# Gathered expert rows: one indirect transfer per tile or two

**Trace summary.** The page is one execution under the profiler, slowest core; times in us unless marked ns, Lnnn a source line. Parts: engine busy times, 40 slices in busy tenths (PEclk is TensorE's granted clock), DMA queues, the critical chain, the costliest instruction groups (busy, mean ns, idle before and its releaser), DMA issues.

```text
span 2634.0 us, 36933 instructions
## 1 busy us (share of the span) xinstructions
PE 2520.0 (96%) x15410; PEld 2105.2 (80%) x15410; DVE 1347.4 (51%) x2632; ACT 418.5 (16%) x1206; POOL 236.3 (9%) x256
## 2 busy tenths in 40 slices
PE   6999999999998899999999999889999999999998
PEld 5557999999998765699999999878666677776665
DVE  3743887888754285188887885435400010541001
ACT  2121121110111122022211111112100000420000
POOL 0000113121211000002222221100000000000000
PEclk9999999999999999999999999999999999889999
DMA  5312799999999532169999999983244342003442
GB/s 197 112 64 105 284 370 394 393 405 421 418 421 421 222 124 96 65 226 396 355 418 397 413 418 418 421 324 129 92 148 159 144 160 97 1 1 128 159 145 94
DMA packets 88086, 642.18 MB, mean 244 GB/s; under 512 B 11723, under 2 KB 14258, under 8 KB 15486
## 3 DMA queue, kind: packets, MB, share of 16 engines
q1 hardware_dynamic: 55580, 420.85, 41.1%
q0 software_dynamic: 31360, 218.33, 20.3%
q10 hardware_dynamic: 994, 0.82, 0.1%
HBM read 638.69 MB, written 1.06 MB: 243 GB/s over the span
## 4 chain that ended last, share of the span: by engine, by line
PE 64%; DMA 20%; DVE 10%; issue 4%; ACT 1%; DVEq 0%; SPq 0%; POOL 0%; POOLq 0%; PEldq 0%; ACTq 0%
DMA arena<-in_expert_rows,choice_by_pair 20%; PE bank L755 13%; PE bank L506 9%; PE bank L520 8%; PE bank L528 8%; PE bank L471 4%; DVE arena L1619 3%; PE bank L483 3%; PE bank L780 3%; PE bank L887 2%; PE bank L433 1%; DVE arena L1606 1%; DVE weight_ring L1724 1%; PE bank L769 1%; PE bank L936 1%
## 5 line engine op out<-in xcount | busy, mean ns | idle before, releaser
L780 PE MATMUL bank<-arena,weight_ring 128*128 128x152 f32 x4096 | 551.1, 294 | 24.0 <-DMA weight_ring<-in_experts 23.6
L780 PEld LDWEIGHTS bank<-arena,weight_ring 128*128 128x128 f32 x4096 | 532.9, 190 | 37.6 <-DMA weight_ring<-in_experts 34.0
L755 PE MATMUL bank<-hidden_T,weight_ring 128*128 128x152 f32 x4096 | 542.0, 294 | 11.5 <-ACT arena L1125 11.5
L755 PEld LDWEIGHTS bank<-hidden_T,weight_ring 128*128 128x128 f32 x4096 | 532.8, 190 | 13.6 <-issue 13.5
L1606 DVE CUSTOM_DVE_ANT_0 arena<-arena 128x1024 f32<-128x1024 f32 x208 | 254.2, 1222 | 238.5 <-DMA arena<-in_expert_rows,choice_by_pair 238.1
L1001 POOL DMA_INDIRECT arena<-in_expert_rows,choice_by_pair x208 | 209.4, 1007 | 853.0 <-DVE arena L1619 804.4
L1619 DVE SCALAR_TENSOR_TENSOR arena<-arena,pair_weights 128x1024 f32<-128x1024 f32 x202 | 258.6, 1280 | 0.2
L506 PE MATMUL bank<-hidden_T,weight_ring 128*128 128x256 f32 (+1 forms) x1088 | 242.0, 383 | 14.1 <-DMA weight_ring<-in_dense_h 7.5
L506 PEld LDWEIGHTS bank<-hidden_T,weight_ring 128*128 128x128 f32 (+1 forms) x1088 | 202.9, 188 | 47.7 <-issue 9.0
L520 PEld LDWEIGHTS bank<-hidden_T,weight_ring 128*128 128x128 f32 x1024 | 194.6, 190 | 52.9 <-issue 29.7
L1764 DVE TENSOR_TENSOR weight_ring<-weight_ring 128x256 f32<-128x256 f32 x64 | 27.2, 426 | 409.1 <-ACT weight_ring L1184 409.1
(11 more groups left out here) (331 smaller groups left out, 2069.3 us busy)
## 6 DMA issues: line engine op xcount, KB each, us to landing
weight_ring<-in_experts SPq DMA_DIRECT2D x256, 1024.0 KB
weight_ring<-in_mlp SPq DMA_DIRECT2D x64, 1024.0 KB
weight_ring<-in_dense_h SPq DMA_DIRECT2D x22, 2048.0 KB, 7.8
weight_ring<-in_dense_nsa SPq DMA_DIRECT2D x9, 2048.0 KB, 7.7
weight_ring<-in_dense_rg SPq DMA_DIRECT2D x7, 2048.0 KB, 7.7
arena<-in_expert_rows,choice_by_pair POOLq DMA_INDIRECT x208
arena<-distance_bias_scratch SPq DMA_DIRECT2D x2, 768.0 KB, 5.9
residual<-in_x SPq DMA_DIRECT2D x1, 1024.0 KB
```

Source lines behind the costliest of these rows:

```text
L755: last = mm(bank[s % 2][:, 0:DT_TOK], w[:, k * P:(k + 1) * P], HT[:, k, 0:DT_TOK], start=k == 0, stop=k == KD - 1)
L780: last = mm(bank[4 + k // 2][:, (k % 2) * DT_TOK:(k % 2 + 1) * DT_TOK], w[:, k * P:(k + 1) * P], HACT[:, s, :], start=s == 0 and k % 2 == ...
```

**Timings so far.**

| what | us |
|---|---|
| median of 3 runs | 2637.81 |
| the profiled execution | 2635.89 |
| its span, first to last instruction | 2634.0 |
| PE busy | 2520.0 (96%) |
| DVE busy | 1347.4 (51%) |
| POOL busy | 236.3 (9%) |
| software queue (gathers), share of 16 engines | 20.3%, 218.33 MB |
| hardware queue, share of 16 engines | 41.1%, 420.85 MB |

**Task.**

```python
def peer_ffn(x, w_query, sub_keys, down, up):
    ...                                  # per token: 8 heads, the 16 best of 128 x 128 experts each
    def expert_block(args):
        xb, ib, gb = args
        a = jnp.einsum('thkd,td->thk', down[ib], xb).astype(jnp.float32)
        c = (gb * jax.nn.gelu(a)).astype(up.dtype)
        return jnp.einsum('thk,thkd->td', c, up[ib]).astype(x.dtype)
```

**Patch.** The table `expert_rows` is divided into `down_rows` and `up_rows`, each with rows of 4 KB. POOL issues two indirect transfers per tile, 208 for each layer instead of 104. The down half of a buffer is refilled when `pair_dot` says that the dot of tile j - 4 is done, the up half when `pair_added` says that its accumulation is done. Each half has its own semaphores: `dot(j)` waits for the down rows alone, `weigh(j)` for the up rows too. The bytes, the arithmetic and all other transfers stay the same.

```diff
-        pair_loaded = [ctx.enter_context(nc.semaphore(f"pair_loaded{i}")) for i in range(GBUF)]
+        down_loaded = [ctx.enter_context(nc.semaphore(f"down_loaded{i}")) for i in range(GBUF)]
+        up_loaded = [ctx.enter_context(nc.semaphore(f"up_loaded{i}")) for i in range(GBUF)]
...
+                    chosen = bass.IndirectOffsetOnAxis(ap=picked[:, 0, j:j + 1].bitcast(U32), axis=0)
                     if j >= GBUF:
 
+                        pool.wait_ge(S["pair_dot"], j - GBUF + 1)
+                    pool.indirect_dma_start(PAIR[:, j % GBUF, 0:D], None, I["down_rows"], chosen).then_inc(down_loaded[j % GBUF], 16)
+                    if j >= GBUF:
+
                         pool.wait_ge(S["pair_added"], j - GBUF + 1)
-                    pool.indirect_dma_start(PAIR[:, j % GBUF, :], None, I["expert_rows"],
-                                            bass.IndirectOffsetOnAxis(ap=picked[:, 0, j:j + 1].bitcast(U32), axis=0)).then_inc(
-                                                pair_loaded[j % GBUF], 16)
+                    pool.indirect_dma_start(PAIR[:, j % GBUF, D:2 * D], None, I["up_rows"], chosen).then_inc(up_loaded[j % GBUF], 16)
...
                 def dot(j):
...
-                    dve.wait_ge(pair_loaded[j % GBUF], 16 * (n + j // GBUF + 1))
+                    dve.wait_ge(down_loaded[j % GBUF], 16 * (n + j // GBUF + 1))
...
                 def weigh(j):
 
+                    n = len(range(j % GBUF, TILES, GBUF)) * l
+                    dve.wait_ge(up_loaded[j % GBUF], 16 * (n + j // GBUF + 1))
                     dve.wait_ge(S["pair_weight"], j + 1)
...
-    m["expert_rows"] = np.concatenate([a["peer_down"].reshape(-1, D), a["peer_up"].reshape(-1, D)], 1)
+    m["down_rows"], m["up_rows"] = a["peer_down"].reshape(-1, D), a["peer_up"].reshape(-1, D)
```

**Effect.** The kernel now needs 1.1% more time.

The changed kernel took 2661.68 us, the median of four runs (2659.8 to 2665.35). The kernel before took 2636.84 in the runs beside it (2628.29 to 2643.39). The medians differ by 24.8 us, 0.94%; the ratio on record is 1.0106, with a 95% interval of 1.0086 to 1.0127. The forecast was 2684, 47 us slower. The profiled execution took 2659.8 us around a span of 2657.7. Direction and mechanism came out; the size was half.

What follows compares the result with a forecast made beforehand. It took all transfer time ahead of the last gather's landing as the bound. 12.5 + 12.3 - 1.2 - 1.3 = 22.3 us a layer, 44.6 for two, 47.2 with the clock, gave 2683, stated as 2684; range 2642 to 2702.

Steps and rivals of the forecast that it cites:

- Turns by row: In the last stretch, engines alternate queues by row, so 8 KB step rows get ahead of 4 KB gather rows.
- part two: Before the fold, three steps and the next section's 2 MB block go ahead of the last gathers: +12.3 us a layer.
- Turns by byte: Rival on queue sharing in the last stretch: only the row price counts, +20 us, 2657 us; chance 0.24.
- Part one: Gathers in the full stretch: 4 KB rows cost 0.137 us more per tile, 91 tiles, +12.5 us a layer.
- Part three: Half buffers handed back separately: -1.2 us a layer in the slack, -1.3 us between last landing and fold.
- barely covers it: In the last few tiles, a tile's 2.63 us of transfer was said to barely cover POOL's two issues, 2.54 us.
- the fifth rival: POOL's two issues a tile become the bound in the last stretch, up to 1 us a tile: 2700 us; chance 0.05.
- Part four: At the fold, layer 0 also pays for the lowered clock after PE's idle time: +2.6 us once.
- free rows: Rival on gathers: 4 KB rows cost no more per byte than 8 KB rows, 2660 us; chance 0.12.

Runs made afterwards that it cites:

- equal_rows: The changed kernel with each expert step loaded in two transfers of 4 KB rows, like the gathers; 2661.13 us, ratio 1.0100 to the kernel before.
- blocks_wait: The changed kernel with SP waiting for the layer's last accumulation before issuing the next section's weight blocks; 2653.05 us, ratio 1.0073 to the kernel before.
- whole_handback: The changed kernel with the down half also refilled only after the tile's accumulation; 2667.35 us, ratio 1.0118 to the kernel before.
- before_late_fold: The kernel before with only the fold moved, from s = NKEYS - 8 to NKEYS - 2; 2624.41 us, ratio 0.9964 to the kernel before.
- late_fold: blocks_wait with the fold moved from s = NKEYS - 8 to NKEYS - 2; 2627.50 us, ratio 0.9968 to the kernel before.
- late_halves: late_fold with half transfers only for a layer's last 12 or last 8 tiles, the others fetched whole; 2625.73 and 2624.98 us.
- before_4k_steps: The kernel before, gathers still in 8 KB rows, with each expert step loaded in two transfers of 4 KB rows; 2679.16 us, ratio 1.0185.

**Why the prediction was half right.**

**Turns by row, the mechanism: right.** Steps and gathers shared 1 to 1 with equal rows (before, equal_rows), 2 to 1 with the gathers' rows halved, 1 to 2 with the steps' halved. That is what the Trainium skill ("DMA: Bandwidth & Descriptors", section "Queues, rings and completion order") says of packet boundaries, and 7.53 us for two steps and one tile agrees with it. No waits for steps, dots 6.3 us apart (forecast 6.5), 35.8 us at the fold, the block issued at 845.51: each sign that part two named is there. Turns by byte had 0.24, and fell.

**Part two, the size: 12.3 forecast, 9.4 measured.** I counted three steps and a block as wholly moved ahead, 5.24 MB, and that term was too large. The queues show 3.95 MB in layer 0 and 3.23 in layer 1: 9.4 and 7.7 us at 421 GB/s. By these bytes, part of steps 125 to 127 had already landed before the last gather in the kernel before. blocks_wait gives the block alone 4.3 us, for 4.8.

**Part one, the row price: the step that failed.** I took 0.137 us a tile from the output store's 399 GB/s, the only row with 4 KB rows. Three readings give half of it, the second of them with a mix of one tile and one step taken for the whole stretch. The software queue's share went from 20.3% of 2634.0 to 20.7% of 2657.7, 15.4 us over 208 tiles: 0.074 (0.062 to 0.087 by the rounding of the shares). The row on the page:

```profile
q0 software_dynamic: 61312, 218.35, 20.7%
```

415 GB/s in place of 421 makes a mix of one tile and one step, 2.10 MB, 0.07 longer. equal_rows has 0.073. So 91 x 0.073 is 6.6 us a layer, not 12.5. The Trainium skill ("DMA: Bandwidth & Descriptors", section "Bandwidth"), with about 3 cycles a packet, gave 0.03 us as an estimate, which was too small; the measurement decides. The line through three sizes was drawn with a write to device memory as its end. And even the 6.6 were hardly paid in the end: both kernels moved 223.5 MB by 868.7. The changed kernel lost 1 to 2% where before ran at 421, and won it back where before ran at 393 to 405. From 436 to 616 us the rate was 404 GB/s before, 413 after, 410 in whole_handback, and 410 in before_late_fold, which has the instructions of before up to there:

```profile
436.00:616.00 180.00, 175.74 (x1399) 174.74 (x1398) 149.53 (x192) 29.55 (x120) 39.70 (x39) 1.00 1.00 410
```

So two executions of the same instructions differ by 6 GB/s there, and one pair of profiles can't tell what of the gain is the change's. All the traces together say more. In the 300 us from a layer's first gather the two queues moved 119.6 and 119.8 MB in the changed kernel, and 119.5 in the mean of the six layers in which the halves are handed back separately (the change, blocks_wait, late_fold; 118.4 to 119.8); in whole_handback it was 118.5 and 118.7, in eight layers with 8 KB gathers (before, before_late_fold and the two late_halves) 117.3 to 119.1, 118.1 in the mean. So in the mean some 1.4 MB, 3.2 us a layer, belong to the change, and, as far as the two layers of whole_handback can tell, the larger part of them goes with the separate hand-back. In the 253 us behind that, the changed kernel moved 103.9 and 103.7 MB, before and before_late_fold 105.7 to 106.0: 2.1 MB or some 5 us less, in part the row price and in part the end below full rate. Over both stretches it is 223.5 MB for 223.5 to 224.4, so the rate as a whole cost about 1 us a layer.

**Part three: one half right.** By the medians the hand-back was worth 2.8 us a layer, for 1.2 + 1.3, a difference that lies within the noise; but it was not at the end, where I put half of it: the 3.87 us from landing to fold became 3.9 (879.09 to 883.00), since one dot and two accumulations follow each other on VectorE whether or not the up rows came later. At the end the rate fell to 346 or 347 GB/s, at DMA shares of 0.89 and 0.97: from 862.91 on, POOL issued a half every 1.25 us, next to VectorE's 2.5 us a tile. That is close to the fifth rival, though an issue took no longer than before (0.94 us and 0.30 to the next), and its price was about 1 us a layer (10.4 for 9.3), not 8; my "barely covers it" was too kind.

**Part four: right.** Fold to `back` steps took 6.2 us in layer 0 (883.00 to 889.20) at clock 0.50, for 4.0 before: 2.2, for 2.6.

**The sum as measured:** layer 0, 9.4 for the order, 1.0 for an end below full rate, 2.2 for the clock: 12.6, and 12.55 is what the trace has. The row price and the better filled middle cancel in this pair of executions, and to within about 1 us in the others. That a rival (free rows, 2660) lies closest to the time is chance: rows are not free, as equal_rows shows.

**What to carry to other kernels.**

Where two DMA queues competed here, the size of their rows was a priority: halving the rows of one gave the other two thirds. Before using it, ask who finishes last, and what the favoured side does with its lead; here PE spent it in one wait, and moving the place where it waits (one number) was worth more than any split. An experiment that puts the ratio back by making everything small pays with the row price what it wins on the order, so read the order from the periods, not from the time.

**What the runs showed of the hardware.**

- Steps and tiles of 1.05 MB share by row to within a per cent: 7.53 us for two of one and one of the other in two kernels with the ratio turned round.
- Halving rows from 8 to 4 KB costs 0.073 us per 1.05 MB, 3%. A tile then has 8 more rows on each of 16 engines, so a row costs some 0.009 us beside its bytes, half of what the store suggested.
- An indirect transfer of 128 rows occupies POOL for 0.94 us and the next follows 0.30 us later, whether its rows have 8 KB or 4 KB. Two a tile are 2.5 us, as long as the transfer itself.
- When PE waited some 3 us in each step (before_4k_steps, 756 to 836 us), the mean granted clock of that window was 0.89.
